# Own-token projections from plain f32 weights in two column halves, 22 weight buffers in place of 16, and a store in two DMAs

## What was changed

Only the 20 pieces for all tokens are still split, rounded three chunks ahead of their use (`AHEAD`), and VectorE makes their whole lower part; GpSimd splits nothing. The 68 own pieces are multiplied straight from their load buffers by four plain f32 matmuls with a 64 wide stationary operand, even and odd blocks in the two halves of the bank, as `wq` was. The stationary operands have no lower parts any more. There are 22 buffers (`SLOTS`), each with the time from which it is free and the event that frees it: six at the start, two after the GLA decay, one after the query turn, then more as earlier tensors end, and eight in the room of the split parts after the last `fv` piece (`KV_END`). A buffer of a split piece is free once it is split, that of an own piece once it has been multiplied. The store of y is two DMAs with the tokens as the outermost dimension.

```diff
+KEY_VALUE = [n for n, (name, _, _) in enumerate(PIECE_ORDER) if name in BY_KEY + BY_ROW]
+PART_OF = {n: j for j, n in enumerate(KEY_VALUE)}
+KV_END = KEY_VALUE[-1] + 1
+SPLIT = 4
+AHEAD = 3
+SPLIT_AT = [[n for n in KEY_VALUE[2:] if max(n // 2 - AHEAD, 0) == chunk] for chunk in range(len(ORDER))]
+
+
+SLOTS = [(128 + 4 * s, 0, None) for s in range(6)]
+SLOTS += [(120 + 4 * s, behind_step("gla_decay"), "decay") for s in range(2)]
+SLOTS += [(192, behind_step("fq_fold"), "q_turned")]
+SLOTS += [(112 + 4 * s, GV_END, "gv_used") for s in range(2)]
+SLOTS += [(104, behind_step("gla_norm"), "squares_read")]
+SLOTS += [(84 + 4 * s, behind_step("gla_turn"), "gla_turned") for s in range(2)]
+SLOTS += [(152 + 4 * s, KV_END, "kv_used") for s in range(2 * SPLIT)]
...
+    for n in range(PIECES):
+        s = min(range(len(SLOTS)), key=lambda s: (free[s], s))
...
+        free[s] = n + 1 - (2 * AHEAD if n in PART_OF and n > 2 * AHEAD else 0)
...
+                before = BEFORE[n]
+                if before in PART_OF:
+
+                    sp.wait_ge(S["lo_made"], PART_OF[before] + 1)
+                elif before is not None:
+                    sp.wait_ge(S["piece_used"], before + 1)
...
-            sp.dma_start(out.rearrange("t (h c) -> h t c", h=2), Y[:, :]).then_inc(S["y_stored"], 16)
-            sp.wait_ge(S["y_stored"], 16)
-
-        SHARE = 5 * COLS // 2
+            for half in range(2):
+                sp.dma_start(out[:, half * HALF:(half + 1) * HALF], Y[half * OWN:(half + 1) * OWN, :]).then_inc(S["y_stored"], 16)
+            sp.wait_ge(S["y_stored"], 32)
...
-            for n in range(SPLIT_PIECES):
-                pool.wait_ge(S["hi_made"], n + 1)
-                r, s = raw[PLACE[n]], PART[n]
-                pool.tensor_tensor(lo[s][:, SHARE:], r[:, SHARE:], hi[s][:, SHARE:].bitcast(F32), ALU.subtract
-                                   ).then_inc(S["lo_pool"], 1)
...
-                    for part, w in enumerate((hi, lo)):
-                        mm = pe.matmul(bank[:, place:place + COLS], stand, w[s][:, c], start=begins and kk == 0 and part == 0,
-                                       stop=(k == KD - 1 and part == 1), skip_group_check=name == "bf")
+                    mm = pe.matmul(bank[e * OWN:(e + 1) * OWN, place:place + COLS], stand, raw[PLACE[n]][:, c],
+                                   start=begins and kk < 2, stop=k >= KD - 2, skip_group_check=name == "bf")
...
-                dve.tensor_tensor(lo[s][:, 0:SHARE], raw[PLACE[n]][:, 0:SHARE], hi[s][:, 0:SHARE].bitcast(F32), ALU.subtract
-                                  ).then_inc(S["lo_dve"], 1)
+                j = PART_OF[n]
+                dve.wait_ge(S["hi_made"], j + 1)
+                dve.tensor_tensor(lo[j % SPLIT][:, :], raw[PLACE[n]][:, :], hi[j % SPLIT][:, :].bitcast(F32), ALU.subtract
+                                  ).then_inc(S["lo_made"], 1)
```

More of the change, by code:

```diff
@@ L68 @@
 PIECES = len(PIECE_ORDER)
-SPLIT_PIECES = 2 * AT[WHOLE, 0]
 BEHIND = {
@@ L119, in behind_step, with places @@
     return 2 * next(n for n, steps in enumerate(EXTRAS) if (step, 0) in steps) + 2
-def places(last, count, more):
-    held = {s: None for s in range(count)}
+KEY_VALUE = [n for n, (name, _, _) in enumerate(PIECE_ORDER) if name in BY_KEY + BY_ROW]
[11 more added lines that the diff above has]
+SLOTS += [(152 + 4 * s, KV_END, "kv_used") for s in range(2 * SPLIT)]
+SLOT_KB = [kb for kb, _, _ in SLOTS]
+def places():
+    free = [since for _, since, _ in SLOTS]
+    held = [None] * len(SLOTS)
     place, before = [], []
-    for n in range(last):
-        held.update({count + s: GV_END - 1 for s, since in enumerate(more) if since == n})
-        s = min(held, key=lambda s: (-1 if held[s] is None else held[s], s))
+    for n in range(PIECES):
+        s = min(range(len(SLOTS)), key=lambda s: (free[s], s))
         place.append(s)
@@ L132, in places @@
         held[s] = n
+        free[s] = n + 1 - (2 * AHEAD if n in PART_OF and n > 2 * AHEAD else 0)
     return place, before
[L136 to L146, removed]
[3 rows of a table removed]
[L150 to L155, removed]
+PLACE, BEFORE = places()
 GATHERS = [(group, k) for group in range(HEAD_GROUPS) for k in range(TOPK)]
@@ L342, in decoder_layer @@
         x_loaded = [sem(f"x_loaded{part}") for part in range(4)]
-        raw_loaded = [sem(f"raw_loaded{s}") for s in range(max(PLACE) + 1)]
+        raw_loaded = [sem(f"raw_loaded{s}") for s in range(len(SLOTS) - 4)] + x_loaded
+        loads_before = [0] * (len(SLOTS) - 4) + [1] * 4
         cb_loaded = [sem(f"cb_loaded{b}") for b in range(2)]
@@ L506, in round_piece @@
                 loaded(act, n)
[L507 to L509 removed]
+                j = PART_OF[n]
+                if j >= SPLIT:
+                    act.wait_ge(S["piece_used"], KEY_VALUE[j - SPLIT] + 1)
+                act.activation(hi[j % SPLIT][:, :], raw[PLACE[n]][:, :], ACT.Copy).then_inc(S["hi_made"], 1)
             act.wait_ge(S["consts_made"], ONE_MADE)
@@ L1186, in extra @@
                     dve.tensor_scalar(pr[b][:, :], pr[b][:, :], rinv[b][:, 0:1], None, ALU.mult).then_inc(S["p_normed"], 1)
-                elif name == "values":
-                    dve.wait_ge(S["foxh_made"], i + 1)
-                    for e in range(2):
-                        r = slice(e * OWN, (e + 1) * OWN)
-                        ins = dve.tensor_tensor(FS[r, i, OWN:P], PS[6 + i % 2][r, r], FS[r, i, 0:OWN].bitcast(F32), ALU.subtract)
-                    ins.then_inc(S["foxl_made"], 1)
                 elif name == "gla_norm":
```

152 lines of the change are left out of this document (58 added, 94 removed), and 3 rows, old and new, of the table LEAD.

## The program it belongs to

```python
proj = x @ w_in                  # fq fk fv ff | gq gk gv gg1 | gog zf zg
fox  = forgetting_attention(fq, fk, fv, ff + b_f)           # 16 heads of 64
gla  = gated_linear_attention(gq, gk, gv, log_sigmoid(gg1 @ w_g2 + b_g2) / 16)   # 4 heads
gla  = rms_norm(gla) * silu(gog)
y    = sigmoid(zf) * (fox @ w_br_fox) + sigmoid(zg) * (gla @ w_br_gla)
x    = layer_norm(ALPHA * x + y @ w_o)
q    = x @ wq                    # PEER: 8 heads, two halves of 128 against 128 sub-keys each
idx, gate = top16 of the pair sums, softmax
x    = layer_norm(ALPHA * x + sum(gelu(x . u_tab[idx]) * gate * v_tab[idx]))
```

## Baseline

| | us |
|---|---|
| time, median of 3 runs | 514.41 (511.41 to 524.84) |
| the profiled execution's own time | 512.3 |
| its span, first to last instruction on the slowest core | 510.5 |
| spans of the eight cores | 504.5 to 510.5 |
| TensorE, VectorE, GpSimd, ScalarE busy | 373.3, 306.4, 202.9, 185.9 |

### One profiled run, no edit

One profiled execution on the slowest core, in us unless ns is written; L12 is line 12 of the kernel. 1 busy time (PEld: TensorE's weight loads), 2 busy tenths in 40 slices (PEclk: granted clock), 3 DMA queues, 4 the chain that ended last, 5 costly groups with the idle time before them and its releaser, 6 DMA issues.

```text
span 510.5 us, 6038 instructions; the slowest of 8 cores (504.5 to 510.5 us)
## 1 busy us (share of the span) xinstructions
PE 373.3 (73%) x2154; PEld 264.2 (52%) x2154; DVE 306.4 (60%) x576; ACT 185.9 (36%) x278; POOL 202.9 (40%) x176
## 2 busy tenths in 40 slices
PE   6999699999999889989589937534744454434560
PEld 2868679988797669979587725101211111111110
DVE  2666869545757961695857516999944444444352
ACT  3679454245756875456743202312000000000001
POOL 4464434235565743555734270125463222231000
PEclk9988799999999989989898986667687667676685
DMA  7996376228654959496979699999999999999970
GB/s 225 304 269 215 111 223 207 83 51 280 220 155 133 322 164 322 149 288 199 301 239 288 203 284 332 342 336 336 342 340 317 340 341 337 338 341 343 320 271 21
DMA packets 28196, 130.60 MB, mean 256 GB/s; under 512 B 3476, under 2 KB 3540, under 8 KB 19846
## 3 DMA queue, kind: packets, MB, share of 16 engines
q0 software_dynamic: 9216, 67.11, 38.9%
q1 hardware_dynamic: 17558, 60.91, 38.2%
q10 hardware_dynamic: 1392, 2.20, 1.7%
HBM read 129.91 MB, written 0.29 MB: 255 GB/s over the span
## 4 chain that ended last, share of the span: by engine, by line
PE 38%; DMA 25%; DVE 17%; issue 7%; ACT 5%; POOL 2%; another core or an unknown queue 2%; ACTq 0%; SPq 0%; POOLq 0%; DVEq 0%
DMA gathered<-in_uv_tab,expert 22%; PE bank L773 9%; DVE piece_lo L1042 7%; PE bank L792 7%; PE bank L740 5%; PE bank L808 3%; PE bank L1029 2%; PE bank L871 2%; PE bank L758 2%; POOL piece_lo L477 2%; DMA piece_raw<-in_w_pieces 2%; DMA c_scratch<-ff_sum 2%; DVE u_products L1359 1%; ACT piece_hi L509 1%
## 5 line engine op out<-in xcount | busy, mean ns | idle before, releaser
L477 POOL TENSOR_TENSOR piece_lo<-piece_raw,piece_hi 128x384 fp32r<-128x384 f32 x88 | 132.6, 1532 | 134.0 <-ACT piece_hi L509 134.0
L1029 PE MATMUL bank<-gathered,select 128*64 128x512 f32 x256 | 88.2, 853 | 88.6 <-DVE select L1370 88.6
L1042 DVE TENSOR_TENSOR piece_lo<-piece_raw,piece_hi 128x640 fp32r<-128x640 f32 x88 | 104.5, 1222 | 49.3 <-ACT piece_hi L509 48.0
L1359 DVE CUSTOM_DVE_ANT_0 u_products<-gathered,x_rows 128x1024 f32<-128x1024 f32 x64 | 77.3, 1227 | 66.1 <-DMA gathered<-in_uv_tab,expert 66.0
L497 POOL DMA_INDIRECT gathered<-in_uv_tab,expert x64 | 65.2, 1019 | 127.2 <-PE bank L1029 90.1
L509 ACT ACTIVATE piece_hi<-piece_raw 128x1024 fp32r<-128x1024 f32 x88 | 88.8, 1053 | 62.8 <-PE bank L773 26.3
L1029 PEld LDWEIGHTS bank<-gathered,select 128*64 128x64 f32 x256 | 23.9, 196 | 152.9 <-DVE select L1370 104.2
L713 ACT ACTIVATE coefficients<-u_dots 128x4 f32<-128x4 f32 (+2 forms) x18 | 3.7, 205 | 150.4 <-DVE u_dots L1359 150.4
L792 PE MATMUL bank<-piece_hi,x_own_parts 128*128 128x256 f32 x144 | 40.1, 311 | 6.2 <-DVE piece_lo L1042 5.3
L792 PE MATMUL bank<-piece_lo,x_own_parts 128*128 128x256 f32 x144 | 38.6, 300 | 0.0
L773 PE MATMUL bank<-piece_hi,xT_hi 128*128 128x256 f32 x128 | 36.5, 285 | 0.7 <-POOL piece_lo L477 0.7
(11 more groups left out here) (267 smaller groups left out, 616.2 us busy)
## 6 DMA issues: line engine op xcount, KB each, us to landing
piece_raw<-in_w_pieces SPq DMA_DIRECT2D x98, 512.0 KB, 6.6
piece_more<-in_w_pieces SPq DMA_DIRECT2D x6, 512.0 KB, 9.7
xT_raw<-in_xT SPq DMA_DIRECT2D x4, 512.0 KB, 9.7
x_rows_raw<-in_x_rows SPq DMA_DIRECT2D x1, 2048.0 KB, 13.2
c_rows<-c_scratch ACTq DMA_DIRECT2D x16, 128.0 KB, 4.7
subkeysT<-in_subkeys SPq DMA_DIRECT2D x1, 1024.0 KB, 7.5
gathered<-in_uv_tab,expert POOLq DMA_INDIRECT x64, 29.8
x_own_rows<-in_x_own SPq DMA_DIRECT2D x2, 256.0 KB, 4.8
```

The lines of the kernel that those rows point to most:

```text
L477: pool.tensor_tensor(lo[s][:, SHARE:], r[:, SHARE:], hi[s][:, SHARE:].bitcast(F32), ALU.subtract).then_inc(S["lo_pool"], 1)
L1029: mm = pe.matmul(PS[0][half * OWN:(half + 1) * OWN, :], sel[b % 2][:, k - first, :], tiles[n % TILES][:, D + half * HALF:D + (half + 1) * ...
L1042: dve.tensor_tensor(lo[s][:, 0:SHARE], raw[PLACE[n]][:, 0:SHARE], hi[s][:, 0:SHARE].bitcast(F32), ALU.subtract).then_inc(S["lo_dve"], 1)
L1359: dve.tensor_tensor_reduce(out=u_junk[n % 2][:, :], in0=tiles[n % TILES][:, 0:D], in1=X1[:, :], scale=1.0, scalar=0.0, op0=ALU.mult, op1=A ...
```

## On the chip

The edit saved 3.1% of the run time.

The changed kernel takes 496.1 us in the median of four runs (494.95 to 496.59), the kernel before 511.4 (510.87 to 514.41): a ratio of 0.969, 95% interval 0.966 to 0.973. 3.1% were gained where 4.0% were forecast (492 from 512.3).

A forecast was written before the change was run, and what follows sets the result against it. No engine bounds the whole span: TensorE's path sets when gathers start, then 205.6 us of DMA-bound gathers follow. 512.3 + 0.6 - 20.8 + 4 - 4.4 = 491.7, so 492 us; own case 485 to 503 (0.60), range 479 to 508.

The forecast's parts named there:

- the start: Up to the second value chunk's end: late split-piece loads delay the gate projection, idle time mostly covers it; +0.6 us net.
- the middle: From 148 us to the PEER queries: 131.8 us shrink to 111 as TensorE's waits mostly vanish; -20.8 us.
- the late loads: Loads of w_o, queries, x_own and subkeys after the last value chunk share the DMA engines with the first gathers; +4 us.
- the store: Final output store: with 64 tokens outermost, 16 engines can share it instead of two; -4.4 us.
- What counts is where TensorE waited for it: Gain lies in TensorE's waits for lower halves: 16.8 us at weight loads, 6.9 us at matmuls, partly the same time.
- None of that is end time by itself: Work taken off ScalarE (72 us), VectorE (83 us) and GpSimd (132.6 us) does not itself shorten the run.
- Own pieces: TensorE's matmuls of the core's own tokens: 0.89 us a piece instead of 0.96, at most 5 us over 68.
- the load queue becomes the limit: Rival, 0.15: SP's in-order loads hold up start and later split pairs, middle gains only 10 us; 512, no change.
- column halves are serial: Rival, 0.06: at L781 the halves do not overlap, each own piece costs 1.72 us; 548, slower.
- mode switches cost more: Rival, 0.10: switches between full and half width ahead of the gathers drain a matmul each, 5.7 us more; 497.
- even earlier: Rival, 0.09: no waits stay in the middle and the late loads do not collide with the gathers; 481.
- The signs to look for: L781 at 0.9 us a piece, TensorE gap 33 to 42, x1T near 260, first gather near 270, DMA full from 225.

The follow-up runs named there:

- e9: Changed kernel plus 44 extra matmuls ahead of the gate projection's waits and 20 ahead of the GLA scores'; 487.9 us, 0.958 of the kernel before.
- e3: Changed kernel with the first three pairs of split pieces rounded one chunk later, buffers as they are; 478.7 and 482.1 us, no ratio.
- e4: Changed kernel with own buffers for pieces 8, 9, 14, 15, 18, 19 and the first three split pairs rounded one chunk later; 473.7 us, 0.915 of the kernel before.
- e7: Changed kernel plus idle passes on ScalarE (two) and VectorE (three) per own piece from the 20th on; 504.9 us, 0.974 of the kernel before.
- e10: Changed kernel plus only VectorE's three idle passes per own piece from the 20th on; 503.6 us, 0.990 of the kernel before.
- e11: Changed kernel plus only ScalarE's two idle passes per own piece from the 20th on; 499.8 us, 0.983 of the kernel before.
- e8: Changed kernel where TensorE waits for a GpSimd pass over 384 columns before each own piece from the 20th on; 495.2 us, 0.973 of the kernel before.
- e5: Changed kernel with all four matmuls of an own piece in one column half instead of alternating halves; 521.6 us in one run.
- e1: Changed kernel with the old output store, one DMA with two outermost rows; 497.7 us, 0.962 of the kernel before.

## Afterwards

### Why the prediction was right or wrong

The time fell within the range and the sign was right. For the profiled execution the sum came out 3.3 us too low (491.7, measured 494.95), and that it came so near is in part luck: the start cost 9.6 us more than forecast, while the middle, the late loads and the store together cost 6.3 less (2.7, 3.1 and 0.5).

**The start** is the step that failed. The prediction had the late load 9, the order on ScalarE and the gate projection nearly right (42.8 forecast, 40.14 measured), and then let 4 to 5 us of idle time cover it: +0.6, measured +10.2. Two things were left out. The same thing happens a second time: the decay stands behind the rounding of a piece whose load lands at 74.24, so the scores came at 82.67 and not at 80. And the gap ahead of them is followed by half clock: from the scores to the end of the first value chunk 23.8 us instead of 17.6, 6.2 us that no row of a wait shows. 4.9 + 6.2 - 1.0 for cheaper own pieces behind that makes 10.1. I had +10 on paper as the upper bound and took +2.5. e9 shows the clock's part, e3 and e4 that the order on ScalarE is the cause of the waits. e4 also shows that the +0.6 was wrong in a second way: with a better order this stretch ends 10 us earlier than before the change.

**The middle** came to -23.5 instead of -20.8, so the size was near, but the reason given was in good part wrong. "What counts is where TensorE waited for it" named the lower halves; e7, e10 and e11 show that 5 to 12 us in the median of the cores come back from work on VectorE or ScalarE that nobody waits for, and e8 that a wait for a GpSimd pass by itself is worth under 1 us. What the prediction set aside ("None of that is end time by itself") was about half of the gain; the chain of the kernel before, with its 27% of splits on VectorE, pointed at it. How the other half divides between waits for lower halves and cheaper pieces was not tried. Seen from TensorE, its idle time between the two joints fell by 12.3 us (13.2 to 0.9), and the granted clock of 0.94 in the earlier trace rows, if 12% of the stretch was at half rate, stands for about 8 us more, by an estimate; which wait caused how much of the second was not tried. The sum itself had errors that cancelled: it kept 4 us of waits that were 0.9, and counted 42 own pieces where 44 run there.

**Own pieces**: 0.89 forecast; in the middle 352 records, eight a piece, take 40.6 us, 0.92. Right by the piece, and e5 shows the reason.

**The late loads** were put at +4 for running beside the gathers; the gathers took 0.9 us longer. The loads behind the last value chunk began at 236.8, not 227, the last landed at 284.5 and the first gather was issued at 277, so they met for 7.5 us and not 4, at less cost. A likely reason: in the kernel before the DMA share from 290 to 296 us, just behind its first gather, was only 0.40, where from 277 to 290 it is now 1.00, so the loads ran where the engines had stood idle. No run varied this term.

**The store**: -4.4 forecast, -4.9 measured, confirmed by e1.

**The rivals.** That the load queue becomes the limit and gives 512 did not come true, but its first half did: the first pairs did hold up the start. The experiments put the holding on ScalarE's order more than on SP's, since buffers alone gave 1.4 us and the order alone about 12. That column halves are serial is refuted by e5. That mode switches cost more gave 497, near the measured time, for the wrong reason: behind a turn of four transposes 32 own matmuls take 3.60 us in the chain, 0.90 a piece, so that what a change of width costs is small: groups of 16, 32 and 48 such matmuls take 1.88, 3.60 and 5.33 us in the chain, at most some 0.15 us a group beyond their number:

```profile
158.76 0.58 PE bank L889 x4
159.34 3.60 PE bank L781 x32
```

The conditions of "even earlier" (481) nearly came true, no waits in the middle and no cost of the loads; the start took that gain.

**The signs to look for**: right for L781, the gap ahead of the gate projection (29.5 to 40.1), no wait for lower halves after 148 us, and the store (2.3 us from issue to landing). Wrong for x1T (266.5, not 260), the first gather (277, not 270) and the full DMA (0.93 and more from 241 on, not 225), late in the main by what the start lost.

### What to carry to other kernels

When work moves to a later load, follow every queue in order past it: what stands behind it there may be needed sooner than the piece itself, and moving that step ahead was worth more here than another buffer. Count a gap of TensorE once for its length, and allow for a second cost, the half clock that may follow it. And time taken off an engine that looks half idle is worth what the steps behind it in its queue are worth to the engine that waits for them.

### What the runs showed of the hardware

- In the changed kernel's first profile the cores stood idle 2.1 to 3.1 us ahead of the GLA scores, and on all eight the steps behind took 22.3 to 24.9 us instead of 17.6. In its second profile, with 1.2 to 2.9 us idle, five cores show it (23.7 to 23.9) and three do not (17.5 or 17.6), although one of these stood idle for 2.43 us. The rows of the second profile above show what it is: a granted clock of 0.50, the level of 1.2 GHz, where the run with extra matmuls has 1.00.
- Plain f32 matmuls of 256 columns in alternating column halves take 0.91 us for four, in one half 1.78. The records' own mean is 380 ns in both, so overlap is seen only in the sum.
